# A new calendar for the retention stage: loads, norms, sample products, residual adds and rotation sums moved

## Chip, cores and metric

One Trainium2 chip, 8 cores, the same program on each with its own part of the batch. The time is that of the slowest core in device microseconds. The kernel before took 2115.67 us, the median of 3 runs (2114.77 to 2116.83).

## What is computed

One inference step of a two-layer decoder trunk, for a prompt (8 sequences of 2048 tokens, one per core) and for samples (128 sequences of 4 tokens, 16 per core). Layer 0 mixes by retention, layer 1 by windowed attention; each is followed by a SwiGLU FFN, with an RMS norm ahead of each part. The change touches layer 0's mixer alone. Cut to that:

```
def retention_chunk(S, q, k, v, lg):            # C = 128 tokens; samples: C = 4, S = state_ret
    scores = einsum('bihd,bjhd->bhij', q, k) * decay
    o = einsum('bhij,bjhe->bihe', scores, v) + einsum('bihd,bhde->bihe', q_dec, S)
    S_new = exp(C * lg) * S + einsum('bjhd,bjhe->bhde', k_dec, v)

def retention_mixer(h, S0, w_in, w_out, pos0):  # h = rms_norm(x, gain); 4 heads, key 256, value 512
    q, k, v, g = split(h @ w_in)
    q, k = rope(q, pos), rope(k, pos) / 16      # two halves: x1*cos - x2*sin, x2*cos + x1*sin
    o, S = scan(retention_chunk, ...)
    y = (silu(g) * rms_norm(o)) @ w_out         # x = x + y
```

Outputs are the trunk's result, the new retention states of prompt and samples, and the attention caches.

## The kernel before

All five engines run one hand-written order each, for the whole trunk; semaphores tie them together (`wait_ge` waits for a count, each operation adds one). The prompt's 16 tiles of 128 tokens stay in SBUF as `X` (float32), their normed transpose as `HT` (bfloat16), written tile by tile.

**The retention stage** is a loop of 64 steps k = 16 h + c, over the heads h and in each over the chunks c. TensorE in step k (`pe_ret`): scores of chunk k; the projections of the gate g and of v for chunk k+1 (`pe_tokens`, 8 matmuls of 512 columns each); transposes of k for chunk k+1 (`pe_ktr`) and of the gated output of chunk k-1 (`pe_otr`); the sample product (`pe_state`); the state update `kv`; the output `o`; the output projection of chunk k-1 (`pe_y`, 8 matmuls); and, in the second and third step of each group of four, a projection slice of k and one of q for the next four chunks (`pe_slice`, 16 matmuls of 512 columns, L452). The steps of a group of four are called by their place, 0 to 3.

**Around it.** VectorE masks the scores (`dve_stm`, L910), rotates q and k (`dve_rope`, L876 to L884: four multiplies out of PSUM and two adds per slice), updates the samples' states (`dve_s0`, L922) and the prompt's state `Sf` (`dve_sf`, L947 and L950), pads the sample operands (`dve_pads`, L936 and L937), adds the residual (`dve_x`, L956, 1024 columns) and forms the gate product (`dve_gated`, L967). ScalarE copies or converts v, the gate, the transposes, both states (`act_sb` L765, `act_state` L692) and squares for the norms (L395, L759; copies L412). GpSimd takes the powers of the norms (L403, L406, L815, L818) and issues the weight loads, which convert to bfloat16.

**Norms.** Each of the 16 tiles and the sample tile needs a square on ScalarE, a power on GpSimd, a scaled copy on ScalarE, 8 transposes on TensorE (L422) and a multiply on VectorE (L432). Tiles 0 to 3 come ahead of step 0; the rest at the end of steps, by this table, each tile in full before the next:

```
{0: (4, 5, 6, 7), 1: (NT,), 3: (8, 9), 4: (10, 11), 7: (12, 13), 8: (14, 15)}
```

**Samples.** 64 states (16 sequences by 4 heads, 512 KB each) pass through two SBUF buffers `S0`: load, convert to `S0b` (one buffer, ScalarE), product, update, store, and the load of the next but one follows when the store has landed. SyncE issues these (L1054, L1059). Step k takes sample k-1, with two each in steps 4 to 6. `act_state` of the next step's sample stands at the end of a step. The store of the prompt's final state of a head, `sp_out`, is also SyncE's (L1086), between the sample's store and load; the first `dve_sf` of the next head waits for it.

**PSUM.** Eight banks: 0 and 1 serve the sample's update and the output projection, 2 and 3 the prompt's state update and the slices, 4 scores and v, 5 and 6 in turn gate, output and transposes, 7 the samples' output. `claim` makes TensorE wait for whoever reads a bank last.

**Loads.** `LOADS` names the step in which GpSimd issues each weight block (1 MB, for q and k 512 KB, counted after conversion); a load also waits for the last but one to land and for the readers of its ring region.

## Time and profile before

| | us |
|---|---|
| median of 3 runs | 2115.67 |
| the profiled execution, whole time | 2113.98 |
| its span, slowest core | 2112.4 |
| spans of the eight cores | 2101.5 to 2112.4 |
| before step 0 | 49.7 |
| steps 0 to 9 | 182.5 |
| steps 10 to 63 | 576.5 |
| FFN 0, attention, FFN 1 | 1303.7 |

The stages are read at the starts of the score matmuls on the slowest core. TensorE's granted clock over the span is 0.965. A row of instructions gives start and duration in us, engine, line of the kernel, operation, destination and source, shape and type, and count; in brackets how long the engine had been idle and what released it. SPq and POOLq are the queues that issue DMAs. R stands for any SBUF tile, PS for PSUM.

### The profile page before, as it was taken

Reading aid. Unit: us, or ns where it says so; the run is one execution under the profiler, and the core shown is the slowest. Engines: PE = TensorE matmul, PEld = TensorE weight load, DVE = VectorE, ACT = ScalarE, POOL = GpSimd, SP = SyncE. Lnnn points to the kernel's source line nnn. Section 1 sums busy time; section 2 is a strip of 40 time slices with the busy share of each in tenths; the row PEclk is TensorE's granted clock in tenths of the full one; section 3 lists DMA queues with packets and bytes.
Section 4 is the critical chain, followed back from the end, with each engine's and each line's share of the span. In section 5 each row is a group of like instructions: output and inputs, shape, how many; then the busy total and the mean of one; then the engine's idle time right before and its main releaser. Section 6 shows DMA issues by size and latency. Waiting matters only on the chain.

```text
span 2112.4 us, 30775 instructions; the slowest of 8 cores (2101.5 to 2112.4 us)
## 1 busy us (share of the span) xinstructions
PE 1876.6 (89%) x10647; PEld 883.6 (42%) x10850; DVE 1068.8 (51%) x1544; ACT 737.4 (35%) x1201; POOL 260.6 (12%) x463
## 2 busy tenths in 40 slices
PE   4657889998998998999999997788887899999998
PEld 1323334443444444444444444344443344444444
DVE  2445566766676775333334446565663333343444
ACT  2443444444445664111111135466665311111111
POOL 1211111111111111000000012322331000000000
PEclk9878999999999999999999999899998999999999
DMA  9325264254445445084030320300004250322104
GB/s 203 85 62 130 82 149 131 100 135 127 130 120 134 127 123 115 3 131 68 13 46 7 59 41 1 58 4 1 1 8 67 42 93 1 61 29 32 31 1 165
DMA packets 103830, 153.86 MB, mean 73 GB/s; under 512 B 6464, under 2 KB 56640, under 8 KB 103616
## 3 DMA queue, kind: packets, MB, share of 16 engines
q0 software_dynamic: 59920, 59.91, 19.1%
q1 hardware_dynamic: 43760, 91.97, 12.9%
q8 instruction: 91, 1.49, 0.3%
q14 instruction: 59, 0.48, 0.1%
HBM read 167.08 MB, written 48.76 MB: 102 GB/s over the span
## 4 chain that ended last, share of the span: by engine, by line
PE 72%; DVE 11%; issue 6%; DMA 4%; ACT 4%; POOL 1%; DVEq 0%; ACTq 0%; SPq 0%; POOLq 0%
PE PS L1107 29%; PE PS L1150 14%; PE PS L452 5%; PE PS L473 5%; PE PS L502 4%; PE PS L1405 3%; PE PS L1338 3%; DVE R L922 2%; DMA sp_out<-R 2%; PE PS L1326 1%; PE PS L1367 1%; ACT R L395 1%; DMA ss_out<-R 1%; PE PS L422 1%; DVE R L1589 1%
## 5 line engine op out<-in xcount | busy, mean ns | idle before, releaser
L1107 PE MATMUL PS<-R 128*128 128x512 bf16 (+1 forms) x3468 | 660.1, 343 | 3.1 <-DVE R L1130 0.3
L1107 PEld LDWEIGHTS PS<-R 128*128 128x128 bf16 x3520 | 301.9, 98 | 346.5 <-issue 12.0
L1115 ACT ACTIVATE R<-PS 128x512 bf16<-128x512 f32 (+1 forms) x220 | 114.9, 522 | 766.6 <-PE PS L1107 766.6
L1150 PE MATMUL PS<-R 128*128 128x512 bf16 x1358 | 329.6, 382 | 17.0 <-DVE R L432 6.9
L1130 DVE TENSOR_TENSOR R<-R,PS 128x512 bf16<-128x512 bf16 (+1 forms) x220 | 130.4, 593 | 421.5 <-PE PS L1107 393.1
L1163 DVE TENSOR_TENSOR R<-R,PS 128x1024 f32<-128x1024 f32 x192 | 234.5, 1221 | 158.1 <-PE PS L1150 157.1
L473 PE MATMUL PS<-R 128*128 128x512 bf16 x1006 | 241.1, 389 | 12.4 <-DVE R L910 11.3
L1150 PEld LDWEIGHTS PS<-R 128*128 128x128 bf16 x1408 | 134.6, 98 | 171.4 <-issue 22.0
L473 PEld LDWEIGHTS PS<-R 128*128 128x128 bf16 x1024 | 98.5, 100 | 128.6 <-issue 33.0
L502 PE MATMUL PS<-R 128*128 128x512 bf16 x487 | 119.8, 383 | 20.6 <-DVE R L922 19.1
L922 DVE SCALAR_TENSOR_TENSOR R<-R,PS 128x1024 f32<-128x1024 f32 x64 | 78.2, 1221 | 111.9 <-PE PS L560 111.6
L422 PE MATMUL PS<-R 128*128 128x128 bf16 (+1 forms) x544 | 48.7, 243 | 89.5 <-ACT R L412 84.0
L452 PE MATMUL PS<-R 128*128 128x512 bf16 (+1 forms) x622 | 122.8, 349 | 2.6 <-DVE R L432 1.5
L432 DVE TENSOR_TENSOR R<-PS,R 128x1024 bf16<-128x1024 bf16 (+1 forms) x68 | 80.4, 1187 | 74.4 <-PE PS L422 58.3
L412 ACT ACTIVATE R<-R 128x1024 bf16<-128x1024 f32 (+1 forms) x68 | 78.1, 1148 | 54.0 <-POOL R L406 54.0
L956 DVE TENSOR_TENSOR R<-R,PS 128x1024 f32<-128x1024 f32 x64 | 77.9, 1218 | 32.8 <-PE PS L502 30.4
L697 ACT ACTIVATE R<-PS 128x512 bf16<-128x512 f32 x64 | 38.1, 595 | 158.4 <-PE PS L473 147.7
L815 POOL TENSOR_SCALAR R<-R 128x1 f32<-128x1 f32 x64 | 19.4, 303 | 560.4 <-ACT R L759 560.4
L422 PEld LDWEIGHTS PS<-R 128*128 128x128 bf16 (+1 forms) x544 | 39.6, 109 | 107.1 <-issue 98.6
L502 PEld LDWEIGHTS PS<-R 128*128 128x128 bf16 x512 | 46.6, 98 | 89.6 <-issue 44.1
L1492 ACT ACTIVATE R<-PS 128x1024 bf16<-128x1024 f32 x62 | 61.9, 1020 | 61.9 <-PE PS L1367 61.8
L452 PEld LDWEIGHTS PS<-R 128*128 128x128 bf16 x640 | 55.1, 99 | 65.4 <-issue 7.2
(164 smaller groups left out, 2000.2 us busy)
## 6 DMA issues: line engine op xcount, KB each, us to landing
R<-state SPq DMA_DIRECT2D x64, 512.0 KB, 3.7
ss_out<-R SPq DMA_DIRECT2D x64, 512.0 KB, 2.8
R<-w_ffn_in POOLq DMA_DIRECT2D x16, 1024.0 KB, 11.6
R<-xp SPq DMA_DIRECT2D x16, 512.0 KB, 9.7
R<-w_ret_in POOLq DMA_DIRECT2D x8, 1024.0 KB, 11.2
R<-w_ffn_out POOLq DMA_DIRECT2D x8, 1024.0 KB, 9.8
yp<-R SPq DMA_DIRECT2D x16, 512.0 KB, 2.6
R<-w_ffn_in POOLq DMA_DIRECT2D x8, 768.0 KB, 9.5
```

Source lines behind the costliest of these rows:

```text
L412: q.e.activation(out=self.hb[j % 2][0:n, :], in_=self.X[0:n, t, :], func=AF.Copy, scale=self.nst[0:n, j % 2, 1:2]).then_inc(self.S["act_nc ...
L422: ins = q.e.transpose(out=pb[:, c, 0:n], in_=self.hb[j % 2][0:n, c * 128:(c + 1) * 128], identity=self.ident[0:n, 0:n])
L432: q.e.tensor_tensor(out=self.HT[:, :, t * 128:t * 128 + n], in0=self.psb(self.bank["nt", j])[:, :, 0:n], in1=self.gainT[:, gi, :].unsqueez ...
L452: ins = q.e.matmul(dst(oc), lhsT=w[:, dc, oc * 128:(oc + 1) * 128], rhs=self.HT[:, dc, tok0:tok0 + n], start=dc == 0, stop=dc == 7)
L473: ins = q.e.matmul(self.ps(b), lhsT=self.HT[:, dc, c * 128:(c + 1) * 128], rhs=self.W[name][:, dc, :], start=dc == 0, stop=dc == 7)
L502: ins = q.e.matmul(self.ps(b + hf), lhsT=self.oTg[:, ec, :], rhs=self.W[name][:, ec, hf * 512:(hf + 1) * 512], start=ec == 0, stop=ec == 3)
L922: q.e.scalar_tensor_tensor(out=v, in0=v, scalar=g4[m // NB], in1=self.ps2(b), op0=ALU.mult, op1=ALU.add).then_inc(self.S["dve_s0"], 1)
L1107: ins = q.e.matmul(self.ps(bb)[:, 0:n], lhsT=w[:, dc, u * 128:(u + 1) * 128], rhs=self.HT[:, dc, tok0:tok0 + n], start=dc == 0, stop=dc == 7)
L1115: q.e.activation(out=self.sgl[i % 2][:, 0:n], in_=self.ps(self.bank["unit", i])[:, 0:n], func=AF.Silu).then_inc(self.S["act_fs"], 1)
L1130: q.e.tensor_tensor(out=self.aT[k % 2][:, u, 0:n], in0=self.sgl[i % 2][:, 0:n], in1=self.ps(self.bank["unit", i] + 1)[:, 0:n], op=ALU.mult ...
L1150: ins = q.e.matmul(self.ps(b + hf), lhsT=a[:, u, tt * 128:(tt + 1) * 128], rhs=w[:, u, hf * 512:(hf + 1) * 512], start=u == 0, stop=u == G ...
L1163: q.e.tensor_tensor(out=xv, in0=xv, in1=self.ps2(b), op=ALU.add).then_inc(self.S["dve_fx"], 1)
```

## The change

Retention only; the arithmetic is the same.

- **Norms.** A new table: one or two tiles a step, the sample tile in step 0, tiles 4 to 15 in steps 1 to 9. Two tiles' squares precede their copies. Ahead of step 0 the square of a tile precedes the copy of the one before, and GpSimd does all four powers before it issues the third weight load. From step 6 the square stands early in the step, the copy behind the gate's activation, the transpose between `kv` and `o`.
- **Slices.** Those of group 1 both come in step 3 (banks 0, 1 and 7, 4), the others where they were but in banks 0 and 1, each half with a claim and a semaphore of its own. In step 4 the scores and the k transpose follow the projections.
- **Rotation.** VectorE multiplies half by half into four temporaries (`ta`, `tb`, `tc`, `td`; the second half of the last slice at the start of the next step, ahead of `dve_stm`); GpSimd adds (`pool_rope`).
- **Samples.** They start in step 6 instead of 4 and end in the FFN's first gap as before: heads in steps 6 to 20, 21 to 36, 37 to 48, 49 to 64, with two samples in step 13 and in 39, 41, 44 and 46. The product stands between the g and the v projection, or behind v where the step before had a slice (and in each head's first sample step). `act_state` of the next sample moves from the end of the step to behind the gate's activation, or behind `act_ktok` where the product is late.
- **Outputs.** The output projections of steps 0 to 5 are deferred, two each in steps 4 to 6; their inputs wait in the unused end of the weight ring. The residual add is two operations of 512 columns, each freeing its bank.
- **Loads.** New steps for eight of the weight blocks; ahead of the loop SyncE's tile loads wait for one weight block each; the load of the first output weights waits for tile 5. `sp_out` is issued by ScalarE at the end of a head's last step.
- GpSimd's descriptor area for DMAs is 8192 bytes, and the SBUF region is larger by 8 KB per partition.

```diff
-R_F32 = 53208
+R_F32 = 55256
...
+SFIRST, SLAST = (6, 21, 37, 49), (20, 36, 48, 64)
+SQK = {f - 2: h for h, f in enumerate(SFIRST)}
+NORMS = {0: (NT,), 1: (4,), 2: (5, 6), 3: (7,), 4: (8, 9), 5: (10, 11), 6: (12,), 7: (13,), 8: (14,), 9: (15,)}
+
+def _sample_plan():
+    at = {}
+    for h in range(RH):
+        f, n = SFIRST[h], SLAST[h] - SFIRST[h] + 1
+        twice = [f + (i + 1) * n // (NB - n + 1) for i in range(NB - n)]
+        s = 0
+        for k in range(f, f + n):
+            for _ in range(2 if k in twice else 1):
+                at.setdefault(k, []).append(NB * h + s)
+                s += 1
...
+def slices(k):
+
+    g, cc = k // 4, k % 4
+    if k == 3:
+        return [("k", 1), ("q", 1)]
+    if k > 3 and g < 15 and cc in (1, 2):
+        return [("kq"[cc - 1], g + 1)]
+    return []
+
+def outs(k):
+
+    if k < 4:
+        return []
+    return [2 * (k - 4), 2 * (k - 4) + 1] if k < 7 else [k - 1]
...
-        self.nc = bass.Bass("TRN2", target_bir_lowering=False)
+        self.nc = bass.Bass("TRN2", target_bir_lowering=False, dynamic_dma_scratch_size=8192)
...
+            ms = SAMPLES.get(k, [])
+
+            late = bool(slices(k - 1)) or k in SFIRST
+            if k != 4:
+                self.pe_ret_scores(q, k)
             if k + 1 < NK:
                 self.pe_tokens(q, "g", k + 1, bg)
+            if ms and not late:
+                self.pe_state(q, ms[0], 0)
+            if k + 1 < NK:
                 self.pe_tokens(q, "v", k + 1, 4)
+            if ms and late:
+                self.pe_state(q, ms[0], 0)
+            if k == 4:
+                self.pe_ret_scores(q, k)
...
+            for m in ms[1:]:
+                self.pe_state(q, m, 0)
+            if h == RH - 1 and c >= 3:
+                self.pe_nt(q, 1, c - 3, 4)
+            if k > 5:
+                for t in NORMS.get(k, ()):
+                    self.pe_nt(q, 0, t, 4)
...
+            for kk in outs(k):
+                self.pe_y(q, kk, 0)
+
+            if k <= 5:
+                for i, t in enumerate(NORMS.get(k, ())):
+                    self.pe_nt(q, 0, t, (7, 0)[i])
+            for i, (what, gg) in enumerate(slices(k)):
+                self.pe_slice(q, what, gg, ((0, 1), (7, 4))[i])
+            if k in SQK:
+                self.pe_sqk(q, SQK[k], 0, 1)
+            if k + 1 in SFIRST:
+                hh = SFIRST.index(k + 1)
+                self.pe_svg(q, hh, 0 if hh else 7)
+            if k - 3 in SLAST:
+                self.pe_sy(q, SLAST.index(k - 3), 0)
...
+            if k + 1 < NK:
                 self.act_sg(q, k + 1)
+            if ms and not late and ms[0] + 1 < RH * NB:
+                self.act_state(q, ms[0] + 1)
...
+            if k + 1 < NK:
                 self.act_vc(q, k + 1)
             if k:
                 self.act_otg(q, k - 1)
...
+            if ms and late and ms[0] + 1 < RH * NB:
+                self.act_state(q, ms[0] + 1)
...
             self.act_sqr(q, k)
             if c < NT - 1:
                 self.act_sb(q, k)
...
+            else:
+                self.store_sp(q, h)
...
+    def pool_rope(self, q, what, i):
...
+        q.wait_ge("dve_rope", 4 * at + 3)
+        q.e.tensor_tensor(out=out[:, 1, :], in0=self.tc[:, c0:c0 + n], in1=self.td[:, c0:c0 + n], op=ALU.add).then_inc(inc, 1)
+        q.wait_ge("dve_rope", 4 * at + 4)
+        q.e.tensor_tensor(out=out[:, 0, :], in0=self.ta[:, c0:c0 + n], in1=self.tb[:, c0:c0 + n], op=ALU.subtract).then_inc(inc, 1)
...
-    LOADS = {0: ("ro0",), 4: ("rq1",), 5: ("rk1",), 7: ("rv1",), 12: ("rg1",), 15: ("ro1",), 16: ("rq2",), 17: ("rk2",), 20: ("rv2",), 27: ("rg2",),
-             31: ("ro2",), 32: ("rq3",), 33: ("rk3",), 36: ("rv3",), 43: ("rg3",), 47: ("ro3",), 48: ("fg0_0",), 52: ("fu0_0",), 59: ("fo0_0",)}
+    LOADS = {5: ("rq1",), 6: ("rk1",), 8: ("rv1",), 12: ("rg1",), 15: ("ro1",), 17: ("rq2",), 19: ("rk2",), 24: ("rv2",), 27: ("rg2",),
+             31: ("ro2",), 32: ("rq3",), 33: ("rk3",), 39: ("rv3",), 43: ("rg3",), 47: ("ro3",), 48: ("fg0_0",), 53: ("fu0_0",), 59: ("fo0_0",)}
...
-        for t in range(2):
+        for t in range(4):
             self.pool_nrs(q, 0, t)
         self.load_w(q, "rv0")
-        for t in range(2, 4):
-            self.pool_nrs(q, 0, t)
         self.load_w(q, "rg0")
-        self.load_rope(q, 4)
+        self.pool_rope(q, "q", 0)
+        self.pool_rope(q, "k", 0)
...
+        q.wait_ge("pool_rope", 2 * ROPE_AT[what, i] - (2 if what == "sk" else 0))
+        q.e.scalar_tensor_tensor(out=tcs[:, c0:c0 + n], in0=x, scalar=scale, in1=cs, op0=ALU.mult, op1=ALU.mult).then_inc(inc, 1)
+        q.e.scalar_tensor_tensor(out=tsn[:, c0:c0 + n], in0=x, scalar=scale, in1=sn, op0=ALU.mult, op1=ALU.mult).then_inc(inc, 1)
...
+        for hf in range(2):
+            xv = self.X[:, c, hf * 512:(hf + 1) * 512]
+            q.wait_ge("pe_y", 2 * k + hf + 1)
+            q.e.tensor_tensor(out=xv, in0=xv, in1=self.ps(b + hf), op=ALU.add).then_inc(self.S["dve_x"], 1)
...
+    def store_sp(self, q, h):
+        q.wait_ge("dve_sf", 16 * h + 16)
+        q.e.dma_start(out=self.dout["sp_out"][h].rearrange("(c p) e -> p c e", p=128), in_=self.Sf).then_inc(self.S["spo"], 16)
```

## Rows read from the trace of the kernel before

**Rows 1.** The page: its first line, and the chain that ended last by engine.

```profile
span 2112.4 us, 30775 instructions; the slowest of 8 cores (2101.5 to 2112.4 us)
...
PE 72%; DVE 11%; issue 6%; DMA 4%; ACT 4%; POOL 1%; DVEq 0%; ACTq 0%; SPq 0%; POOLq 0%
...
```

**Rows 2.** Stages: window, length, busy us of each engine, TensorE's granted clock, DMA share, GB/s.

```profile
...
0.00:49.70 49.70, 18.68 (x81) 8.91 (x83) 13.10 (x20) 11.21 (x15) 9.96 (x21) 0.93 0.98 192
49.70:232.20 182.50, 118.28 (x618) 56.11 (x629) 80.24 (x127) 79.30 (x126) 26.95 (x56) 0.81 0.36 94
232.20:808.70 576.50, 523.14 (x2843) 238.57 (x2898) 392.68 (x652) 294.22 (x500) 83.67 (x159) 0.99 0.45 126
808.70:2112.40 1303.70, 1216.52 (x7108) 579.97 (x7240) 582.76 (x746) 352.64 (x560) 140.02 (x227) 0.98 0.24 42
232.21:272.53 40.32, 37.32 (x193) 16.65 (x196) 27.24 (x44) 19.07 (x32) 5.23 (x9) 1.00 0.44 121
292.90:310.50 17.60, 11.04 (x64) 5.13 (x61) 8.96 (x23) 7.01 (x14) 1.34 (x4) 0.91 0.70 160
...
```

**Rows 3.** Timeline ahead of step 0, in order of start.

```profile
...
17.47 2.35 DVE L432 TENSOR_TENSOR R<-PS,R 128x1024 bf16<-128x1024 bf16 x2 [15.95 <-DMA R<-c_rowmask]
20.24 0.98 POOL L378 DMA_DIRECT2D R<-w_ret_in  x1 [6.37 <-DMA R<-w_ret_in]
...
29.49 9.45 PE L452 MATMUL PS<-R 128*128 128x512 bf16 x31 [1.48 <-DVE R L432]
...
44.46 0.37 PE L482 MATMUL PS<-R 128*128 128x128 bf16 x2 [5.52 <-DVE R L884]
...
```

**Rows 4.** Waits in steps 0 to 9: us in total, times, longest.

```profile
...
PE PS L422 <- ACT R L412: 48.0, 13, 9.0
...
PE PS L556 <- ACT R L692: 9.8, 3, 6.7
...
```

**Rows 5.** Waits in steps 10 to 63: us in total, times, longest.

```profile
...
PE PS L502 <- DVE R L922: 17.3, 42, 0.8
DVE R L947 <- DMA sp_out<-R: 16.6, 3, 6.5
...
PE PS L525 <- DVE R L947: 14.7, 3, 5.9
...
PE PS L473 <- DVE R L910: 11.3, 21, 1.3
...
ACT R L692 <- DMA R<-state: 6.1, 4, 2.1
...
```

**Rows 6.** Timeline of step 12, the first of a group of four.

```profile
...
254.21 1.89 PE L473 MATMUL PS<-R 128*128 128x512 bf16 x8 [0.56 <-DVE R L910]
...
257.27 1.22 DVE L922 SCALAR_TENSOR_TENSOR R<-R,PS 128x1024 f32<-128x1024 f32 x1 [3.21 <-PE PS L560]
...
258.64 1.89 PE L502 MATMUL PS<-R 128*128 128x512 bf16 x7 [0.36 <-DVE R L922]
...
```

**Rows 7.** Groups by form over the whole span: count, busy us, mean ns, idle before.

```profile
...
L937 DVE TENSOR_TENSOR R<-R 64x256 bf16<-64x256 bf16 x64 | 26.2, 410 | 0.0
...
L1551 POOL TENSOR_TENSOR R<-R 128x640 f32<-128x640 f32 x16 | 24.5, 1532 | 65.8 <-DVE R L1589 65.8
...
L881 DVE SCALAR_TENSOR_TENSOR R<-PS,R 128x512 f32<-128x512 f32 x32 | 22.1, 692 | 3.3
...
```

**Rows 8.** DMA issues in 258 to 263, 276 to 284 and 292 to 294 us: KB, us to landing.

```profile
...
R<-w_ret_in POOLq DMA_DIRECT2D x1, 1024.0 KB, 11.6
...
R<-state SPq DMA_DIRECT2D x1, 512.0 KB, 9.5
...
ss_out<-R SPq DMA_DIRECT2D x1, 512.0 KB, 2.9
R<-state SPq DMA_DIRECT2D x1, 512.0 KB, 3.3
...
sp_out<-R SPq DMA_DIRECT2D x1, 512.0 KB, 12.2
```

More of the change, by code:

```diff
@@ L161 @@
        "dve_ds", "dve_on"]
[L163 removed]
+    + ["pool_nrs", "pool_gn", "pool_srs", "pool_rope", "pool_tab", "pool_rot"]
 )
@@ L1039, in load_dec @@
+            self.dve_gated(q, k)
+            for what, g in slices(k)[:-1]:
+                self.dve_rope(q, what, g, 0)
+                self.dve_rope(q, what, g, 1)
+            if slices(k):
+                self.dve_rope(q, *slices(k)[-1], 0)
+            if k - 3 in SLAST:
+                self.dve_sy(q, SLAST.index(k - 3))
     def load_dec(self, q, h):
```

412 lines of the change are left out of this document (200 added, 212 removed).

## The prediction

> **What bounds the kernel now.** The page first: over the 2112.4 us span the chain of work that ended last is TensorE for 72% and VectorE for 11% [rows 1]. The stages say where TensorE sits idle [rows 2]. Before the first step (0 to 49.7 us) it is busy 18.7 us. In steps 0 to 9 (182.5 us) it is busy 118.3 us at a granted clock of 0.81, so 64 us are idle. In steps 10 to 63 (576.5 us) it is busy 523.1 us at 0.99: 53 us idle. The remaining 1303.7 us (both FFNs, the attention layer) are not touched. A step below starts with its score matmuls.
>
> The idle time has four sources. At the start the first projection waits for the normed tiles until 29.49, because GpSimd stood 6.37 us behind a weight load with two tiles' norms queued behind it; after it TensorE waits 5.52 us for the rotation [rows 3]. In steps 0 to 9, 48.0 us are waits of the norm transposes for ScalarE, thirteen of them, and 9.8 us waits of the sample product for its converted state [rows 4]. At a head's boundary the state of the prompt can't be overwritten before its store has landed: VectorE waits 16.6 us over three boundaries and TensorE behind it 14.7 us [rows 5]. In the steady steps there is a wait of 0.56 us of the v tokens for the masked scores (VectorE is late with the previous gate product) and one of 0.36 us of the output product for the sample's state update, whose banks it takes [rows 5, 6]: 11.3 and 17.3 us over steps 10 to 63. A four-step period is 40.3 us with TensorE 37.3 us busy, so this loop is nearly TensorE-bound and offers at most 3 us per period.
>
> **Part 1: the prologue, -8 us.** GpSimd now does all four norm steps before it waits for the load; ScalarE squares one tile ahead of its copies. The last tile's norm starts when the tile is there instead of behind the load: that gives back most of the 6.37 us, I take 6 [rows 3]. The rotation is four VectorE multiplies per slice (about 0.69 us each) and two adds on GpSimd. No add of this shape ran there; the nearest row is 1.54 us for 640 elements [rows 7], so 1.23 us for 512, two per slice 2.5 us. Lower bound 0.69 us as on VectorE, upper 1.54. The k slice reuses the q slice's temporaries, so the multiplies wait for GpSimd's adds: the chain is 12 us instead of 8.6 after both slices, but it now starts while the projection runs, and the v tokens stand ahead of the k transpose, inside the old 5.52 us wait. Net 2 more us. Bounds 3 to 12.
>
> **Part 2: steps 0 to 9, -28 us.** Thirteen norms stay, but one or two per step instead of four in step 0, and from step 6 the square is issued early in the step and the transpose in the middle, behind 4 us of tokens. A lone norm at a step's end still costs TensorE about 5.9 us: squares of the group norm, state copy, square, power, copy in series on ScalarE, as the first one does now. New idle by step: 5.9, 5.9, 7 (two tiles), 7.6 (with the wait for the normed tile before both slices), 6.8 (the scores of step 4 wait 2.8 us for q's rotation; the two output products hide half of the norms), 5.7, then about 4 in steps 6 to 9: 43 us against 64, so -21. The deferred output products are all still done (two each in steps 4 to 6) and cost nothing extra. Samples start at step 6 instead of 4, so five fewer fall in here: -3.3 us at 0.65 each. Less idling should leave more of the clock, now 0.81: -4. Bounds: -15 (norm waits stay as long) to -40 (all norms hidden but the first four).
>
> The loads gate none of this by my count: the weights rg0 and tiles 4 to 7 now go one after the other, and steps 1 to 3 come one tile each.
>
> **Part 3: head boundaries, -15 us.** The store of the prompt's state moves from SyncE's queue, where it stood behind a sample's store and load, to ScalarE's, right behind the group norm's square. It took 12.2 us with a 1 MB weight load ahead of it [rows 8]; it is now issued about a microsecond before that load. I take it as landed in 6 us, in time for the next update at about 5.4 us into the next step; 14.7 us of waits go [rows 5]. Bounds: 0 (it still shares with the load) to -18 with the slow clock that followed (0.91 in that step [rows 2]). The Trainium skill, DMA: Bandwidth & Descriptors, section Issuing engines are not separate DMA queues, says that transfers of all engines share the same 16 DMA engines and interleave, so the change of queue alone saves only issue time. By it the gain would be only what the earlier issue brings; the row of 12.2 us, a transfer beside two others, agrees that they share.
>
> **Part 4: steady steps, -9 us.** Where no slice preceded (two steps of four) the sample product now stands between g and v tokens: it fills the 0.56 us wait. Its state update then ends before the output product: 0.36 goes too. The residual add in halves ends 0.6 us sooner and so does the gate product behind it. Against that: slices now take banks 0 and 1 and must wait for the two residual halves (0.36 us in one slice step, 0.57 in the other), the v tokens behind a slice wait 0.2 us for the masked scores, since the second rotation half stands ahead of them on VectorE, and one wait is new. ScalarE's conversion of the next sample state moves from the end of the step to the middle, ahead of the v copy, the transposed output and the group norm. It needs the load that follows the previous store: 2.9 plus 3.3 us uncontended [rows 8]. Behind a step that has its product late, the update ends at about 5.8 us, the load lands at 12.1, and a step of 7.7 us has ScalarE there at 10.5; TensorE notices from 11.2: 0.95 us. Period: 8.45 + 11.3 + 11.8 + 7.9 = 39.5 us against 40.3 [rows 2], -0.7, thirteen times. Bounds: -1.9 (no conversion wait) to +1 per period.
>
> **Part 5: +11 us.** The five samples deferred from the start come here: +3.3. Five steps take two samples; the second one's update stands behind the prompt's update (1.2 us) and holds the output product 1.5 us: +7.5.
>
> **Part 6: weight loads beside the sample ring, +17 us.** With a 1 MB load under way a state load took 9.5 us instead of 3.3 [rows 8]; before, ScalarE waited only 6.1 us in four places [rows 5], since its conversion came late in the step. Now it has under 1 us of slack in the steps without a slice, and behind it stand the v copy and the transposed output that the output product needs. Seven loads fall in the last step of a group of four (15, 27, 31, 39, 43, 47, 59): there both the state load and the next store run beside it, 2.5 us each over the normal wait. Bounds 0 and 40. The other loads meet slice steps, which cover them.
>
> **At nothing:** the smaller descriptor area for GpSimd's loads. No row shows what it does; an issue that had to wait for one load to drain would cost up to 11.6 us [rows 8], and rotation adds stand behind it. With at most two loads in flight I take 0. GpSimd's 32 slices of 2.5 us add 80 us to an engine that is idle most of the time; in a slice's next step the adds end at 4.3 us, the group norm asks for it at 7.
>
> **Sum:** -8 - 28 - 15 - 9 + 11 + 17 = -32. The profiled execution took 2113.98 us in all, so 2082; the median of the three runs is 1.7 above it: 2084 us.
>
> **Rivals.**
> A, the sample ring never shows (0.27): the load lands before ScalarE asks, collisions stay hidden. Parts 4 and 6 become -20 and 0: -60 to -50, some 2056 to 2064. For it: only 6.1 us of such waits now [rows 5]. Against: the conversion moves 5 us earlier in the step, its store only 2.7.
> B, the start is set by arrivals, not by norms (0.13): the serialised loads (weights, then tiles) make steps 0 to 3 wait; parts 1 and 2 give -15 together: 2103. For it: the DMA share is 0.98 before the first step; against: 0.36 in steps 0 to 9 [rows 2].
> C, the ring paces every step, slower (0.06): if store, load and conversion take 2 us more than I count (as where one lies beside another), each of the 27 steps without a slice waits 2 to 3 us for the transposed output behind the conversion, +65, and parts 1 to 5 give -45: 2134. It decides above 1.2 us per such step.
> D, GpSimd's adds hold VectorE (0.03): an add of 1.23 us would block an operation per slice, 32 times, +39 at the most: 2120. Only the sample's pad product (0.41 us [rows 7]) reads two operands from SBUF next to them, some 3 us away from the adds. The Trainium skill, SBUF — State Buffer, section Who interferes with whom, has it that a VectorE instruction with two SBUF inputs and a GpSimd one that reads SBUF block each other for the whole instruction; no trace here shows it either way, and by that rule D is right if the two coincide.
> E, no net change (0.03).
>
> **Numbers.** My forecast's own case, 2070 to 2100, gets 0.48. For 8 in 10 I add A down to 2054 and B up to 2108: 2054 to 2108. 0.2% is 4.2 us and about what a measurement of this kernel can tell from no change. Faster 0.88 (forecast, A, B), same 0.04, slower 0.08 (C, D).
>
> **What would show it.** Step 0's scores near 42 us instead of 49.8 and step 10's near 196 instead of 232; the norm transposes' waits for the copy near 35 us. No wait of the state's first copy for its store at steps 16, 32, 48. A period of about 39.5 us; waits of ScalarE's conversion for the state load grown from 6 to over 40 us, with TensorE's output product waiting for the transposed output. GpSimd's adds at 1.2 us. The forecast fails if the conversion's waits stay small (A) or appear in every step (C), or if TensorE's first 100 us wait for loads (B).

## The result, and the profile after

The changed kernel takes 2130.73 us, the median of 4 runs (2129.79 to 2134.97); the kernel before took 2115.22 us beside it (4 runs, 2113.83 to 2116.83). The ratio is 1.0071 with a 95% interval of 1.0059 to 1.0084: slower by 15 us (0.7%), where the prediction had 2084 us and 88% for faster. Some executions of every kernel are disturbed, with a lower clock on one die or both; all ratios use undisturbed ones alone.

The page of the kernel after: its first line, and the chain that ended last by engine.

```profile
span 2128.2 us, 31183 instructions; the slowest of 8 cores (2109.0 to 2128.2 us)
...
PE 76%; DMA 7%; issue 6%; DVE 6%; ACT 4%; POOL 1%; DVEq 0%; ACTq 0%; POOLq 0%; SPq 0%
...
```

The DMA share of the chain is 7% where it was 4%, and VectorE's 6% where it was 11% [rows 1]. So something was taken off VectorE, and something new waits for transfers. The stages tell where. Windows of the kernel after, on its slowest core; columns as in [rows 2]: before step 0, steps 0 to 9, steps 10 to 63, the rest, then the clean period of steps 24 to 27 (no long stall, no second sample), then step 16.

```profile
...
0.00:42.16 42.16, 18.77 (x82) 8.81 (x83) 10.24 (x16) 11.23 (x15) 13.79 (x23) 0.94 0.93 160
42.16:196.12 153.96, 113.79 (x611) 52.48 (x610) 67.62 (x106) 73.08 (x121) 38.38 (x70) 0.85 0.42 93
196.12:824.60 628.48, 550.50 (x2920) 235.26 (x2919) 370.53 (x660) 293.61 (x506) 145.08 (x223) 0.95 0.46 125
824.60:2128.20 1303.60, 1228.24 (x7242) 580.68 (x7239) 582.74 (x746) 352.76 (x560) 140.68 (x228) 0.98 0.23 42
358.90:397.84 38.94, 37.88 (x199) 16.19 (x197) 25.51 (x45) 17.77 (x32) 8.64 (x12) 1.00 0.51 131
263.18:280.87 17.69, 8.84 (x41) 3.50 (x40) 5.44 (x10) 4.52 (x8) 2.57 (x5) 0.77 0.76 189
...
```

Against [rows 2]: before step 0 42.2 us instead of 49.7 (predicted 8 us less, 7.5 gained). Steps 0 to 9 154.0 instead of 182.5 (predicted 28 less, 28.5 gained). The untouched rest is 1303.6 instead of 1303.7. All of the loss is in steps 10 to 63: 628.5 us instead of 576.5, where the prediction had 4 more (-15 for the boundaries, -9, +11, +17). The waits of that stage: us in total, times, longest.

```profile
...
ACT R L733 <- DMA R<-state: 84.9, 24, 9.3
...
PE PS L534 <- ACT R L758: 38.5, 11, 8.8
...
PE PS L601 <- ACT R L733: 13.3, 5, 4.8
...
PE PS L449 <- ACT R L743: 7.9, 3, 6.2
...
```

ScalarE's conversion waits 84.9 us for sample states in 24 places, up to 9.3 us at a time; before it was 6.1 us in four places, and no state store appears any more among the waits [rows 5]. Behind it stands the transposed output, and for that TensorE's output product (the output projection `pe_y`, L534) waits 38.5 us, its sample product 13.3 us for the conversion itself (L601), and three norm transposes 7.9 us. One such place, step 16, from the timeline of the kernel after (the brackets give the idle time and its releaser):

```profile
...
263.29 1.89 PE L502 MATMUL PS<-R 128*128 128x512 bf16 x8
...
264.26 0.86 POOL L405 DMA_DIRECT2D R<-w_ret_out  x1
...
266.95 0.37 SPq L1136 DMA_DIRECT2D R<-state  x1
...
267.41 0.42 SPq L1141 DMA_DIRECT2D ss_out<-R  x1
...
275.22 1.06 ACT L733 ACTIVATE R<-R 128x1024 bf16<-128x1024 f32 x1 [9.29 <-DMA R<-state]
...
276.66 0.59 ACT L758 ACTIVATE R<-PS 128x512 bf16<-128x512 bf16 x1
...
277.50 3.57 PE L534 MATMUL PS<-R 128*128 128x512 bf16 x8 [8.85 <-ACT R L758]
...
```

And the transfers issued in 264 to 268 us: KB, us to landing.

```profile
...
R<-w_ret_out POOLq DMA_DIRECT2D x1, 1024.0 KB, 10.3
R<-state SPq DMA_DIRECT2D x1, 512.0 KB, 8.1
ss_out<-R SPq DMA_DIRECT2D x1, 512.0 KB, 9.0
```

The 1 MB weight load goes out at 264.26, the state load at 266.95, the store of the other buffer at 267.41. ScalarE reaches the conversion in its new place at about 266 and stands 9.29 us for that state load, with the v copy, the transposed output and the group norm behind it in its order. TensorE has everything but the transposed output, idles 8.85 us, and then is slow: eight matmuls take 3.57 us (L534) where eight of the same shape took 1.89 before the stall (L502). Step 16's granted clock is 0.77 over its window, and the whole step takes 17.7 us where the same step without a wait takes 7.65 (the third-buffer kernel, below). The store issued at 267.41 takes 9.0 us, and the next load can't go out before that.

### The profile page after: what moved, and what is told of

The parts are those of the page before. It is cut to its first block, busy times and chain, and to the rows that moved or that the text cites. A ratio compares the mean times of both kernels' runs of the same rounds, so it can differ in the third digit from the quotient of the medians.

```text
span 2128.2 us, 31183 instructions; the slowest of 8 cores (2109.0 to 2128.2 us)
## 1 busy us (share of the span) xinstructions
PE 1911.3 (90%) x10850; PEld 877.2 (41%) x10850; DVE 1031.1 (48%) x1528; ACT 730.7 (34%) x1201; POOL 337.9 (16%) x543
## 4 chain that ended last, share of the span: by engine, by line
PE 76%; DMA 7%; issue 6%; DVE 6%; ACT 4%; POOL 1%; DVEq 0%; ACTq 0%; POOLq 0%; SPq 0%
PE PS L1193 29%; PE PS L1236 14%; PE PS L502 9%; PE PS L479 5%; PE PS L534 3%; DMA ss_out<-R 3%; PE PS L1424 3%; DMA R<-state 3%; PE PS L1491 3%; DMA R<-w_ret_in 2%; DVE R L997 1%; PE PS L1412 1%; PE PS L1453 1%; PE PS L449 1%; DVE R L1675 1%
## 5 line engine op out<-in xcount | busy, mean ns | idle before, releaser
L1193 PE MATMUL PS<-R 128*128 128x512 bf16 (+1 forms) x3520 | 664.6, 343 | 0.0
L1236 PE MATMUL PS<-R 128*128 128x512 bf16 x1408 | 337.0, 383 | 12.6 <-DVE R L459 6.4
L1249 DVE TENSOR_TENSOR R<-R,PS 128x1024 f32<-128x1024 f32 x192 | 234.5, 1221 | 158.6 <-PE PS L1236 157.6
L502 PE MATMUL PS<-R 128*128 128x512 bf16 x1024 | 249.6, 392 | 3.3 <-DMA R<-w_ret_in 2.1
L534 PE MATMUL PS<-R 128*128 128x512 bf16 x512 | 136.1, 414 | 42.6 <-ACT R L758 38.5
L502 PEld LDWEIGHTS PS<-R 128*128 128x128 bf16 x1024 | 96.5, 101 | 121.5 <-issue 34.4
L997 DVE SCALAR_TENSOR_TENSOR R<-R,PS 128x1024 f32<-128x1024 f32 x64 | 78.1, 1221 | 132.4 <-PE PS L605 132.4
L479 PE MATMUL PS<-R 128*128 128x512 bf16 (+1 forms) x640 | 128.6, 358 | 14.8 <-DVE R L1034 8.1
L1034 DVE TENSOR_TENSOR R<-R,PS 128x512 f32<-128x512 f32 x128 | 85.8, 681 | 54.8 <-PE PS L534 54.0
L534 PEld LDWEIGHTS PS<-R 128*128 128x128 bf16 x512 | 49.8, 103 | 124.3 <-issue 81.8
L1025 DVE SCALAR_TENSOR_TENSOR R<-R,PS 128x1024 f32<-128x1024 f32 x60 | 72.9, 1215 | 53.1 <-PE PS L692 53.1
L733 ACT ACTIVATE R<-R 128x1024 bf16<-128x1024 f32 x64 | 67.7, 1058 | 86.1 <-DMA R<-state 86.0
L405 POOL DMA_DIRECT2D R<-w_ffn_in x24 | 21.9, 913 | 473.0 <-PE PS L1193 469.6
```

What stands on the lines that cost most here:

```text
L479: ins = q.e.matmul(dst, lhsT=w[:, dc, oc * 128:(oc + 1) * 128], rhs=self.HT[:, dc, tok0:tok0 + n], start=dc == 0, stop=dc == 7)
L502: ins = q.e.matmul(self.ps(b), lhsT=self.HT[:, dc, c * 128:(c + 1) * 128], rhs=self.W[name][:, dc, :], start=dc == 0, stop=dc == 7)
L534: ins = q.e.matmul(self.ps(b + hf), lhsT=self.out_in(k)[:, ec, :], rhs=self.W[name][:, ec, hf * 512:(hf + 1) * 512], start=ec == 0, stop=e ...
L997: q.e.scalar_tensor_tensor(out=v, in0=v, scalar=g4[m // NB], in1=self.ps2(b), op0=ALU.mult, op1=ALU.add).then_inc(self.S["dve_s0"], 1)
L1034: q.e.tensor_tensor(out=xv, in0=xv, in1=self.ps(b + hf), op=ALU.add).then_inc(self.S["dve_x"], 1)
L1193: ins = q.e.matmul(self.ps(bb)[:, 0:n], lhsT=w[:, dc, u * 128:(u + 1) * 128], rhs=self.HT[:, dc, tok0:tok0 + n], start=dc == 0, stop=dc == 7)
```

## The experiments

The kernels named below are the changed one with the edit shown, except where it says that the kernel before is edited.

**1. The conversion back at the step's end.** This takes the slack-poor place away and leaves the ring as it is. (The ring is the set of sample buffers `S0`, two of them here, used in turn: load, conversion, product, update, store, next load.)

```diff
             if k + 1 < NK:
                 self.act_sg(q, k + 1)
-            if ms and not late and ms[0] + 1 < RH * NB:
-                self.act_state(q, ms[0] + 1)
...
-            if ms and late and ms[0] + 1 < RH * NB:
+            if len(ms) > 1:
                 self.act_state(q, ms[0] + 1)
...
-            for m in ms[1:]:
+            for m in ms[-1:]:
```

> The changed kernel (2130.7 us), but ScalarE's conversion of the next sample state stands again at the end of the step; in the steps with two samples the first one stays ahead of the group norm's square. Ring theory (the loss of steps 10 to 63 is the sample load that ScalarE now waits for in mid-step, 86 us, with the transposed output and the v copy behind it, plus the halved clock after each stall): the load gets about 5 us more, the waits of the output product for the transposed output (38.5 us) fall under 10, the time to 2090 to 2105. Rival (bank waits, rotation on GpSimd or the halved adds cost the time): 2125 to 2132, waits moved but the steps as long.

Measured: 0.989 [0.9861, 0.9919] of the kernel before, 1.8% under the kernel after, some 38 us. The waits of this kernel from 190 to 830 us:

```profile
...
ACT R L733 <- DMA R<-state: 36.3, 12, 5.9
...
PE PS L601 <- ACT R L733: 30.3, 12, 6.7
...
```

ScalarE's waits fall from 84.9 us to 36.3, and TensorE now waits 30.3 us for the conversion at its own sample product (L601), which itself has moved ahead in the step. The output product's waits for the transposed output are down to 1.2 us. The order of ScalarE made much of the loss; the ring is late even so.

**2. A third sample buffer,** the conversion left in the middle of the step. The load of sample m+3 follows the store of m, so it goes out one sample sooner relative to its use. The region has the space.

```diff
+        self.S0.append(n([2, 512], F32))
...
-        q.wait_ge(f"s0_{r}", 16 * (m // 2 + 1))
+        r = m % 3
+        q.wait_ge(f"s0_{r}", 16 * (m // 3 + 1))
...
-            if m + 2 < RH * NB:
-                q.wait_ge(f"sso{m % 2}", 16 * (m // 2 + 1))
-                self.load_s0(q, m + 2)
+            if m + 3 < RH * NB:
+                q.wait_ge(f"sso{m % 3}", 16 * (m // 3 + 1))
+                self.load_s0(q, m + 3)
```

> The changed kernel with a third SBUF buffer for the sample states, so each load is issued a whole sample earlier; every order on every engine stays as it is. Ring theory: ScalarE's 86 us of waits for state loads fall under 10, no stall over 2 us is left in steps 10 to 63, the time is 2070 to 2085. Rival (bandwidth: weight loads and samples together are more than the DMA engines move in time): the waits stay above 40 us, 2110 or more. Rival (GpSimd, banks): the waits go and the time stays above 2120.

Measured: 0.9772 [0.9751, 0.9792], 3.0% or 63 us under the kernel after. Its waits from 190 to 830 us:

```profile
...
ACT R L735 <- DMA R<-state: 11.9, 4, 5.2
...
PE PS L480 <- DVE R L1036: 9.4, 21, 1.1
PE PS L535 <- ACT R L760: 9.3, 6, 4.3
...
PE PS L602 <- ACT R L735: 3.5, 2, 1.8
...
```

Its windows: steps 10 to 63, the clean period of steps 24 to 27, step 16, steps 39 to 46.

```profile
...
193.91:770.40 576.49, 532.70 (x2874) 232.76 (x2930) 369.51 (x661) 295.44 (x507) 147.15 (x223) 0.98 0.50 135
343.00:381.38 38.38, 37.67 (x195) 16.19 (x198) 25.52 (x45) 18.12 (x32) 8.71 (x12) 1.00 0.48 133
253.51:261.16 7.65, 7.15 (x40) 3.14 (x40) 5.36 (x10) 4.58 (x8) 2.41 (x5) 1.00 0.86 156
501.02:597.45 96.43, 83.36 (x409) 34.21 (x416) 57.70 (x104) 41.39 (x68) 18.96 (x26) 0.95 0.54 148
...
```

The state waits are 11.9 us instead of 84.9. Steps 10 to 63 take 576.5 us, 52.0 less than in the kernel after, and TensorE's busy and idle time split these: it is busy 532.7 us instead of 550.5 for the same matmuls, and idle 43.8 instead of 78.0. That would make 34 us of waiting and 18 us of matmuls run slower behind the waits, but the second trace has 46 matmul records fewer, and a missing one counts as idle. Two cores with the same number of records in this stage, core 0 of the kernel after and core 1 of this one, split it as 38 and 14:

```profile
...
196.47:817.49 621.02, 547.92 (x2932) 235.85 (x2930) 369.75 (x661) 294.08 (x506) 146.33 (x223) 0.96 0.47 126
...
191.88:761.51 569.63, 534.11 (x2932) 231.78 (x2930) 369.30 (x661) 296.24 (x507) 147.23 (x223) 0.99 0.52 137
...
```

So some 34 to 38 us were waiting and 14 to 18 us slow matmuls. Step 16 takes 7.65 us.

Three signs of the expectation missed narrowly: the time is about a microsecond under its range, the state waits are 11.9 us instead of under 10, and stalls of over 2 us are left in steps 17 (3.4), 33 (3.3) and 45 (4.3). Those of 17 and 45 stand behind ScalarE's wait for a state load. That of step 33 is another: the transposed output is ready, and TensorE waits for head 2's output weights, issued at 420.75 and landed 15.4 us later beside the ring's transfers.

```profile
...
436.52 3.57 PE L535 MATMUL PS<-R 128*128 128x512 bf16 x8 [3.30 <-DMA R<-w_ret_out]
...
```

**3. Both of them.** Third buffer, and the conversion at the end.

> Third buffer and conversion at the end of the step together. Ring theory: nothing left to gain from the second once the first is in: within 5 us of the third buffer alone, and slightly slower if the conversion at the end comes late for the product between g and v. If the two add up, something besides the load stands behind the early conversion.

Measured: 0.9761 [0.974, 0.9782], which is experiment 2 within the interval. With the third buffer it no longer matters, within an interval of some 4 us, where ScalarE converts. So the place of the conversion was never a cost by itself; it is the slack that it took from a ring that had none to spare.

**4. Short weight loads.** From step 12 on each weight load brings one block in eight (one in four for q and k), so their bytes no longer compete with the ring.

```diff
+        elif name in ("rg1", "ro1", "rq2", "rk2", "rv2", "rg2", "ro2", "rq3", "rk3", "rv3", "rg3", "ro3", "fg0_0", "fu0_0", "fo0_0"):
+            q.e.dma_start(out=v[:, 0:1], in_=src[:, 0:1]).then_inc(self.S[f"w{i % 8}"], 16)
```

> The changed kernel, but the weight blocks of heads 1 to 3 loaded from step 12 on, and the first three of the FFN, bring only their first row chunk (an eighth or a quarter of their bytes): the weights used are partly stale, the instructions are the same. If the collisions of weight loads with the ring make the loss, the stalls in steps 12 to 16, 29, 32 and 48 go and the two-sample steps 39 to 46 get shorter: 2085 to 2100. If the ring is too slow by itself (two samples in a step, late product before an early conversion), 2115 or more stays.

Measured: 0.9862 [0.984, 0.9884], 2.1% or 44 us under the kernel after, of the 63 that the third buffer gives. Its waits from 190 to 830 us:

```profile
...
ACT R L735 <- DMA R<-state: 44.1, 19, 6.1
...
PE PS L536 <- ACT R L760: 20.5, 8, 5.7
...
```

Two thirds of the ring's loss come from the weight loads beside it. But 44.1 us of state waits in 19 places remain with an eighth or a quarter of the weight bytes: TensorE's stall in step 16 is still 5.7 us, that of step 12 3.8 and that of step 32 3.6, while that of step 48 is gone. In some steps the loop from store over load to conversion is too long for two buffers by itself.

**5. The kernel before, with the prompt's state stored by ScalarE's queue.** This is the prediction's part 3 alone.

```diff
                 self.act_sb(q, k)
+            else:
+                q.wait_ge("dve_sf", 16 * h + 16)
+                q.e.dma_start(out=self.dout["sp_out"][h].rearrange("(c p) e -> p c e", p=128), in_=self.Sf).then_inc(self.S["spo"], 16)
...
-            if s == NB - 1:
-                q.wait_ge("dve_sf", 16 * h + 16)
-                q.e.dma_start(out=self.dout["sp_out"][h].rearrange("(c p) e -> p c e", p=128), in_=self.Sf).then_inc(self.S["spo"], 16)
```

> The kernel before with one part of the change alone: the store of the prompt's final state issued by ScalarE at the end of a head's last step. If the earlier issue is what frees the next head's first update (part 3 of the prediction), the 14.7 us that TensorE waits over the three boundaries go, 2098 to 2104. Rival (it shares the DMA engines with the weight load and the sample's state wherever it is issued): 2110 to 2116.

Measured: 0.9928 [0.9912, 0.9945], -15.2 us. The transfers that this kernel issues from 290 to 300 us:

```profile
...
R<-w_ret_out POOLq DMA_DIRECT2D x1, 1024.0 KB, 13.2
ss_out<-R SPq DMA_DIRECT2D x1, 512.0 KB, 3.5
sp_out<-R ACTq DMA_DIRECT2D x1, 512.0 KB, 3.9
R<-state SPq DMA_DIRECT2D x1, 512.0 KB, 11.7
```

And its windows: step 16 and step 17.

```profile
...
293.11:304.24 11.13, 9.58 (x66) 4.31 (x62) 8.77 (x23) 5.50 (x12) 0.88 (x2) 1.00 0.90 163
304.24:322.27 18.03, 14.17 (x63) 5.73 (x60) 6.03 (x11) 8.76 (x15) 3.79 (x6) 0.81 0.62 137
...
```

The store is issued at 291.5, now 0.7 us ahead of the weight load instead of 1.5 behind, and lands in 3.9 us instead of 12.2 [rows 8]. Step 16 takes 11.1 us instead of 17.6. The state load of that place takes 11.7 us, about what it took before the edit, in the view of 292 to 294 us of the kernel before:

```profile
...
R<-state SPq DMA_DIRECT2D x1, 512.0 KB, 11.5
...
```

Then it landed while step 16 stood for the prompt's store; now step 16 is over before it lands, and step 17 stalls: 18.0 us, where step 13, the same place of a group, takes 12.2 in this kernel. So the 15 us are a sum: steps 16, 32 and 48 give 19.5 us, and steps 17, 33 and 49 take 7.4 back. The Trainium skill, DMA: Bandwidth & Descriptors, section Issuing engines are not separate DMA queues, says that transfers run on the same 16 DMA engines whichever engine issues them. The rows agree: the weight load beside them takes 12.4 us before and 13.2 here, and what was won is the store's place in the order.

**6. The kernel before, with a third sample buffer** and the smaller descriptor area that makes room for it.

```diff
-        self.nc = bass.Bass("TRN2", target_bir_lowering=False)
+        self.nc = bass.Bass("TRN2", target_bir_lowering=False, dynamic_dma_scratch_size=8192)
...
-            if m + 2 < RH * NB:
+            if m + 3 < RH * NB:
```

> The kernel before with a third sample-state buffer and the small descriptor area. Its conversion came late in the step and waited only 6.1 us in steps 10 to 63 and 13.8 us before, so the ring theory has little to free here: 2100 to 2112, most of it in steps 4 to 6. If it gains as much as in the changed kernel (about 55 us), the ring bound the kernel before too and the change did not bring the stalls. If the small descriptor area costs time, it is slower than 2116.

Measured: 0.9948 [0.9933, 0.9963], -11 us. Its windows, steps 0 to 9 and 10 to 63:

```profile
...
47.47:219.59 172.12, 117.77 (x630) 55.66 (x629) 80.28 (x127) 79.31 (x126) 27.05 (x56) 0.83 0.46 104
219.59:798.80 579.21, 527.89 (x2908) 238.47 (x2907) 392.82 (x652) 294.40 (x501) 83.79 (x159) 0.99 0.49 125
...
```

The gain is in steps 0 to 9 (172.1 us against 182.5), where steps 4 to 6 take two samples each, and 2.2 us ahead of them; steps 10 to 63 are not shorter (579.2 against 576.5 [rows 2]). So before the change the ring of two was long enough for the steady steps, and it is the change that made it too short. The smaller descriptor area was not tested apart from the buffer. Of the 2.7 us by which steps 10 to 63 are longer, 1.9 are in step 48, where TensorE waits longer behind the prompt's store, so no cost of it shows. With three buffers on both sides, the rest of the change is worth 0.9772 / 0.9948 = 0.982, 37 us.

Experiments 7 to 9 undo one part each in the kernel of experiment 2, where the ring doesn't cover what they cost.

**7. The rotation's adds on VectorE.**

```diff
-            if slices(k - 1):
-                self.pool_rope(q, *slices(k - 1)[-1])
...
                 self.dve_rope(q, *slices(k - 1)[-1], 1)
+                self.pool_rope(q, *slices(k - 1)[-1])
```

> The changed kernel with the third buffer (2069 us), the rotation's adds back on VectorE. If GpSimd's adds hurt VectorE or come late, faster than 2069; if they relieve the path from a slice to the masked scores of the next step, two adds of 0.69 us stand ahead of these in half of the steps: 1.4 us more each, some 26 steps, 2095 to 2108.

Measured: 0.9908 [0.9891, 0.9925], +29 us against experiment 2. (`pool_rope` is called in VectorE's order here, for all slices.) The waits from 193 to 800 us have a line that experiment 2 has not: TensorE's v tokens wait for the masked scores (L978), which now stand behind the adds.

```profile
...
PE PS L503 <- DVE R L978: 29.5, 27, 1.6
...
```

**8. The residual add whole.**

```diff
-        for hf in range(2):
-            xv = self.X[:, c, hf * 512:(hf + 1) * 512]
-            q.wait_ge("pe_y", 2 * k + hf + 1)
-            q.e.tensor_tensor(out=xv, in0=xv, in1=self.ps(b + hf), op=ALU.add).then_inc(self.S["dve_x"], 1)
+        q.wait_ge("pe_y", 2 * k + 2)
+        q.e.tensor_tensor(out=self.X[:, c, :], in0=self.X[:, c, :], in1=self.ps2(b), op=ALU.add).then_inc(self.S["dve_x"], 1)
```

> The changed kernel with the third buffer (2069 us), the residual add in one operation of 1024 columns again. The slice behind it then waits for the whole add: about 0.6 us later in each of 27 slice steps, and the gate product 0.5 us later in the others: 2082 to 2095. If the halves bring nothing: 2066 to 2072.

Measured: 0.9995 [0.9984, 1.0007], +47 us against experiment 2, over twice what was expected (13 to 26). The waits from 193 to 800 us:

```profile
...
PE PS L480 <- DVE R L1034: 42.0, 28, 1.8
...
PE PS L627 <- DVE R L1034: 4.6, 3, 1.7
...
```

The slices now wait 42.0 us for the add in 28 places, against 9.4 us in 21 places in experiment 2: some 33 of the 47 us. The expectation had left the slices where the halved add had let them come, in banks 0 and 1, without pricing that: whole, the add holds both banks until its end, and a slice waits up to 1.8 us instead of 1.1. The two edits need each other. Of the parts undone one by one this one costs the most. The samples' projections wait for the same add: L627 4.6 us instead of 1.4, L559 7.0 instead of 5.3. That places 38 of the 41 us between the two profiled executions. The ratios give 6 us more than these executions do.

**9. The sample product always behind v.**

```diff
-            late = bool(slices(k - 1)) or k in SFIRST
+            late = True
```

> The changed kernel with the third buffer (2069 us), the sample product behind the v projection in every step. The v projection then waits 0.1 to 0.5 us for the masked scores again and the output product for the sample's update, in the 24 or so steps that had it ahead: 0.5 to 0.9 us each, 2080 to 2092. If the place of the product does not matter once the loads are in time: 2066 to 2072.

The flag is also ScalarE's, so the conversion stands behind `act_ktok` in every step too, which by experiment 3 costs nothing with three buffers.

Measured: 0.9867 [0.9842, 0.9892], +20 us against experiment 2. The waits from 193 to 800 us show the old wait of the v tokens for the masked scores back, in 20 places:

```profile
...
PE PS L503 <- DVE R L987: 8.4, 20, 1.0
...
```

The steps 17 and 33 don't stall here: 12.0 us each, where experiment 2 has 16.2 and 17.2.

**10. The two-sample steps elsewhere** (40, 41, 44 and 45 instead of 39, 41, 44 and 46), on experiment 2.

```diff
-        twice = [f + (i + 1) * n // (NB - n + 1) for i in range(NB - n)]
+        twice = {0: [13], 2: [40, 41, 44, 45]}.get(h, [])
```

> The changed kernel with the third buffer (2069 us), the two-sample steps of the third head moved from 39, 41, 44, 46 to 40, 41, 44, 45, where no slice stands in the step before: step 39 cost 6.1 us more than its like, 46 4.0, the others 2.0 each, and 45 had a stall of 4.3. 2058 to 2064. If two in a row run the third buffer empty: 2070 or more.

Measured: 0.9778 [0.9753, 0.9803]: nothing gained within the interval, a miss. Steps 39 and 46 are 4 us shorter each, and 40 and 41 take 2.0 and 3.7 of that back. The product waits 2.4 and 2.5 us for a sample's state in steps 41 and 45, as it waited 1.8 in 39 and 46 before.

**11. The kernel after, two buffers, the conversion at the end only in the first step of a group.** This was to see whether the stalling steps can be cured one by one.

```diff
+            at_end = not late and c % 4 == 0
-            if ms and not late and ms[0] + 1 < RH * NB:
+            if ms and not late and not at_end and ms[0] + 1 < RH * NB:
                 self.act_state(q, ms[0] + 1)
```

> The changed kernel with its two buffers; only in the first step of each group of four (the one behind a late product) the conversion stands at the step's end again. The ring theory puts the stalls of steps 12, 16, 24, 28, 32, 40, 44 and 48 there (4.6, 8.9, 0.6, 1.3, 5.7, 2.1, 3.5, 6.5 us on the slowest core): most of these go, those of 13, 29, 41 and 45 stay or grow: 2100 to 2115, between 2131 and the 2095 of the conversion at the end everywhere. If the stall only moves one step on: 2125 or more.

Measured: 1.0023 [0.9991, 1.0055], some 2120 us where the kernel before takes 2116: a miss, between the two ranges. It is about a quarter of what experiment 1 gives, and by the interval anything from almost nothing to a half. The waits from 190 to 830 us:

```profile
...
ACT R L733 <- DMA R<-state: 66.8, 16, 8.4
...
PE PS L601 <- ACT R L733: 27.7, 8, 6.7
...
PE PS L534 <- ACT R L758: 15.9, 6, 6.7
...
```

State waits fall only from 84.9 us to 66.8. The stalls of steps 12, 16, 28, 32 and 48 are gone, and steps 13, 17, 29 and 33 wait instead: in 13 and 17 the sample product for its state (L601; 27.7 us in 8 places over the stage, up to 6.7), in 29 and 33 the output product for the transposed output (L534). A late transfer that is asked for later in one step is late in the next.

**12. Experiments 3 and 10 together:** the best guess at a best version.

```diff
+        self.S0.append(n([2, 512], F32))
...
+        twice = {0: [13], 2: [40, 41, 44, 45]}.get(h, [])
...
-            if ms and not late and ms[0] + 1 < RH * NB:
-                self.act_state(q, ms[0] + 1)
```

> Three buffers, conversion at the end of the step, two-sample steps at 40, 41, 44, 45. With three buffers two stalls of the transposed output are left at the boundaries (3.6 and 3.2 us in steps 17 and 33), where a weight load, the prompt's state and two samples' transfers lie together and ScalarE stood 4.5 us before the transposed output: these go. 2052 to 2066. If the late conversion costs the product between g and v as much: 2066 to 2072.

Measured: 0.9761 [0.9727, 0.9796]: the ratio lies at the upper end of the range, but the step to it from experiments 2 and 3, which the expectation rests on, is missing. Step 17 is down to 11.5 us, as expected. Step 33 still waits 2.2 us, for the output weights. And the product waits 1.9 us for its converted state in each of the two-sample steps 13, 40, 41 and 44, and 4.6 in step 45. Experiments 2, 3 and 12 are the best found, 2.3 to 2.4% faster than the kernel before and 3% faster than the change as it was made.

## Why the prediction was wrong, step by step

**What held.** Part 1: -7.5 us for -8. The timeline of the kernel after, ahead of step 0:

```profile
...
22.30 9.36 PE L479 MATMUL PS<-R 128*128 128x512 bf16 x32 [1.48 <-DVE R L459]
...
36.41 0.27 PE L511 MATMUL PS<-R 128*128 128x128 bf16 x2 [3.02 <-POOL R L902]
...
38.79 3.57 PE L502 MATMUL PS<-R 128*128 128x512 bf16 x8 [2.11 <-DMA R<-w_ret_in]
...
```

The projection starts at 22.30 instead of 29.49 [rows 3], and the k transpose waits 3.02 us for the adds instead of 5.52 for the rotation. Part 2: -28.5 us for -28, and the norm transposes' waits in steps 0 to 9 are 27.5 us in 8 places where 48.0 stood in 13 [rows 4]; predicted was near 35. The agreement of the sum is partly luck: TensorE is idle 40 us there, 3 less than reckoned, and busy 4.5 us less than before where 7.3 were reckoned. Part 3: the store's wait is gone, and alone it is worth 15.2 us for 15, as a sum of 19.5 and -7.4 in which the second term was not foreseen (experiment 5). Part 4 without the conversion's wait: the clean period is 38.38 us in experiment 2 where 39.5 less 0.95 was worked out, 38.55. (With the wait, 40.3 less 39.5 is 0.8 and not 0.7, so the part's own sum is -10.) GpSimd's adds, the kernel after up to 825 us:

```profile
...
L900 POOL TENSOR_TENSOR R<-R 128x512 bf16<-128x512 f32 x32 | 40.5, 1266 | 146.5 <-DVE R L977 146.5
...
```

1.27 us each for the 1.23 taken from [rows 7].

**What failed.** The sample ring: Part 6 (+17) and the conversion's wait in Part 4 (0.95 us thirteen times, 12 us), 29 us together. The runs give 63 us between the kernel after and the same with a third buffer; between their profiled executions it is 59, 52 of them in steps 10 to 63. The mechanism was named right: the conversion ahead of the transposed output, a load beside weight loads, TensorE waiting behind. The size of the term was wrong, for three reasons that the rows show.

First, the price of one collision. The prediction had seven weight loads hit, those that the table gives to steps 15, 27, 31, 39, 43, 47 and 59, at 2.5 us each. A stall of TensorE does follow each of the seven, but the stalls come to 47 us: 8.85 in step 16, 5.4 in steps 28 and 29, 5.7 in 32, 6.9 in 40 and 41, 7.2 in 44 and 45, 6.5 in 48 and 6.2 in 61. Part of these is the ring's own and that of second samples (below). The steps are one later than predicted, because GpSimd issues the load of a table's step behind that step's group norm: the load of step 15 leaves at 264.26, 1.1 us into step 16. There it lasts 10.3 us and lies beside that step's state load and store, of 8.1 and 9.0 us. The other loads bring no such stall, as predicted, also that of step 19, which is the last of a group as well and was not counted. Experiment 11 shows that it isn't a matter of the place: with the first steps relieved, the steps behind them wait.

Second, the ring without weights. 44.1 us of state waits remain when the weights bring next to nothing (experiment 4), about 19 of the 63 us, where 12 were reckoned. Step 12 stalls 4.6 us in the kernel after, and the weight load of its step leaves only behind the stall, at 227.95. The prediction's uncontended 2.9 + 3.3 us [rows 8] were those of a store and a load that ran one at a time. In the kernel after, a load and a store of the ring's two buffers leave within half a microsecond of each other in step 16, and the prompt's store goes beside a sample's at 5.5 us each.

Third, the clock. No term stood for what TensorE does after a stall. The window of step 16 has a granted clock of 0.77, with matmuls at half speed behind the wait (1.2 GHz of 2.4), and over steps 10 to 63 TensorE is busy 14 to 18 us longer for the same work. [Rows 2] had the sign of it: 0.91 in step 16 of the kernel before, against 0.99 over the stage. The prediction used it as a bound for Part 3 and not as a price for Part 6. The waits of Part 6 should have been priced at a third to a half as much again: 38 us idle and 14 slow, or 34 and 18 (experiment 2).

**A smaller miss** is Part 5, +11. With the ring cured, steps 10 to 63 take 576.5 us. The parts other than the ring gave -15, -9 with the 12 us of the conversion's wait taken out, so -21, and +11: 25 us less than before was owed, and none came. Steps 39 to 46 tell a part of it. In the kernel before, with the columns of [rows 2]:

```profile
...
549.54:629.92 80.38, 74.91 (x386) 33.31 (x393) 54.48 (x88) 37.92 (x64) 9.57 (x17) 1.00 0.39 120
...
```

80.4 us, and 96.4 in experiment 2, 16 us more. A samples' output product that moved into step 39 is 1.4 of them. For four second samples 1.5 + 0.65 us each were reckoned, 8.6 in all, and the two periods should have given 3.6 back, so some 10 us are too much; the clock is 0.95 for 1.00. In steps 39 and 46 the product waits 1.8 us for its converted state (L602), and step 45 waits 4.3 us. Steps 17 and 33 account for another 9 us: 16.2 and 17.2 us, where the kernel before takes 11.9 and 12.3. The first waits behind a state load, the second for the output weights (3.4 and 3.3 us), even with three buffers. The samples' projection that moved to steps 20, 36 and 48 (L559) waits 5.3 us there for the residual add. Moving the second samples (experiment 10) did not help.

**The rivals.** C ended on the right side and closest to the time (2134, with 2131 measured), with its place right and its form wrong: it had every step without a slice wait 2 to 3 us. The clean period, steps 24 to 27, waits for almost nothing (38.94 us with 0.58 at step 24), and the loss stands in about a dozen steps with stalls of 1.3 to 8.9 us, which a mean per step hides. It had 6 in 100, and the evidence for more was there: 9.5 us for a state load beside weights [rows 8], 11.5 for the one at the boundary, 18 weight loads, and a slack of under 1 us. A is false: the ring shows. B is false: the first 196 us go as reckoned, though single waits for weights are there (2.11 us at 38.79). D is false: an add takes 1.27 us, and VectorE's multiplies beside them stay at 691 ns (692 in [rows 7]). E is false: the time rose by 15 us, out of -36 ahead of step 10 and +52 behind it. On D: the Trainium skill, SBUF — State Buffer, section Who interferes with whom, has a VectorE instruction with two SBUF inputs and a GpSimd one that reads SBUF block each other. The pad product, the only VectorE instruction of that kind near the adds, takes 409 ns in the kernel after (L1012) against 410 in [rows 7]. In no step does it come nearer than 3.3 us to an add, so this shows that they don't meet, and tells nothing of the rule.

**What stays open.** Why the store and the load of step 12 take 5.2 and 4.6 us in the kernel after, with no other transfer of that core beside them; they are a cause of its stall. And the stalls of steps 17 and 33 with three buffers: with the conversion late (experiment 3) only waits of 1.6 and 2.0 us for the output weights are left there, and an earlier load of these was not tried.

## What to carry to other kernels

Work out the slack of a ring before moving its consumer: it is the time from when a buffer can be released to when its next content is asked for, less the store and the load. Price both at what they take beside the largest transfer that can be in flight, not alone. If the consumer moves earlier by more than its release does, add a buffer in the same edit, and keep work that others need out of the in-order engine's queue behind that wait. Place each transfer at the time when the engine that issues it gets to it, not at its step in a table. And price long stalls of TensorE, here of 3.5 to 9 us, at a third to a half above their length, because in these runs it came back slow.

## What the runs showed that was not expected

- A state load of 512 KB took 3.3 us alone [rows 8], 8.1 us beside a weight load and the ring's own store, and 11.5 and 11.7 us at a head's boundary, beside a weight load and the prompt's store (the kernel before, and experiment 5). The ring's store beside the load of 8.1 us took 9.0 us, and two stores issued 1.2 us apart 5.5 us each. A store issued 0.7 us ahead of a 1 MB weight load took 3.9 us, one issued 1.5 us behind it 12.2.
- Behind its long waits TensorE ran at half its clock for a time: in step 16 of the kernel after, behind 8.85 us, eight matmuls of 512 columns took 3.57 us instead of 1.89; in step 17 of experiment 2, behind 3.43 us, they took 2.54. Behind the wait of 1.48 us in experiment 8 sixteen took 3.61 us, at full speed:

```profile
...
412.77 3.61 PE L480 MATMUL PS<-R 128*128 128x512 bf16 x16 [1.48 <-DVE R L1034]
...
```

- GpSimd's add of two float32 tiles of 128 by 512 into bfloat16 took 1.27 us, against 0.69 us for VectorE's half of the residual add, also 128 by 512. It was worth moving (29 us), because VectorE's time lies on the path there and GpSimd's does not (it is busy 16% of the span).
